# Reordered sums of squares, expert counts ahead of positions, a folding behind the choice, and a result stored in eight chunks

## The diff under test

The mid-layer norms start TensorE's group with the sum of chunks 0 to 5, whose adds each run one chunk further ahead, and end it with chunk 7. The first norm of layer 1 has no vector adds: TensorE multiplies all eight squares. The counts get a bank of their own (bank 0) and stand ahead of the positions (bank 3); VectorE copies the counts aside. The third folding of layer 0's gap stands behind the choice of experts. The result is stored by eight DMAs, each released by its chunk's residual add.

```diff
@@ -309,6 +309,7 @@
         key, at_extra, nextra, incl = (moe(NE, of=1) for _ in range(4))
         unit_and_cap = moe(2 * NE, of=1)
         at_unit, cap = unit_and_cap[:, 0:NE], unit_and_cap[:, NE:2 * NE]
+        counts = moe(NE, of=1)
         place_i = ib("place_i", [P, 3, NT * TOPK], I32)
         unit_k, row_k, gate_k = (moe(NT * TOPK, of=1) for _ in range(3))
         unit_gate = ib("unit_gate", [P, NUX], F32)
@@ -528,7 +529,7 @@
         last_rows_ready = sem("rows_of_the_last_pair_ready")
         first_acc_in = sem("first_sums_of_tokens_in")
         acc_in = [sem(f"sums_of_tokens_in{t}") for t in range(NT)]
-        y_ready = sem("y_ready")
+        y_ready = sem("chunk_of_y_ready")
         y_stored = sem("y_stored")
 
         block = ctx.enter_context(nc.Block())
@@ -668,9 +669,10 @@
                         sp.wait_ge(h_read, 1).then_inc(h_read, -1)
                     load_down(job_down(x), expert("w_down", slice(r, r + 1)))
             sums_back()
-            sp.wait_ge(y_ready, 1).then_inc(y_ready, -1)
-            sp.dma_start(O["yT"], xT[:, :, :]).then_inc(y_stored, 16)
-            sp.wait_ge(y_stored, 16)
+            for c in range(KC):
+                sp.wait_ge(y_ready, 1).then_inc(y_ready, -1)
+                sp.dma_start(O["yT"][:, c, :], xT[:, c, :]).then_inc(y_stored, 16)
+            sp.wait_ge(y_stored, 16 * KC)
 
 
         @block.gpsimd
@@ -833,6 +835,24 @@
                     return mm(o[:, 0:T], c_("ones"), sq[:, 0, :], False, True, True)
                 group(a, squares)
 
+            def mean_square_behind_output():
+                def squares(o):
+                    pe.wait_ge(sq_sum_ready, 1).then_inc(sq_sum_ready, -1)
+                    mm(o[:, 0:T], c_("ones"), sq[:, 0, :], True, False)
+                    for c in range(SUMMED, KC):
+                        pe.wait_ge(late_sq_ready, 1).then_inc(late_sq_ready, -1)
+                        last = mm(o[:, 0:T], c_("ones"), sq[:, c, :], False, c == KC - 1, c == KC - 1)
+                    return last
+                group(a, squares)
+
+            def mean_square_behind_experts():
+                def squares(o):
+                    for c in range(KC):
+                        pe.wait_ge(late_sq_ready, 1).then_inc(late_sq_ready, -1)
+                        last = mm(o[:, 0:T], c_("ones"), sq[:, c, :], c == 0, c == KC - 1, c == KC - 1)
+                    return last
+                group(a, squares)
+
             def wview(w, c=KC):
                 return w[:, 0:c * (SLOT // c)].rearrange("p (c n) -> p c n", c=c)
 
@@ -940,7 +960,7 @@
 
 
                 if l > 0:
-                    mean_square()
+                    mean_square_behind_experts()
                 if l == 0:
                     mod_block()
                     mean_square()
@@ -1159,7 +1179,7 @@
                     group(v, lambda o: out_chunk(o, c, w))
                     if c % 4 == 3:
                         release.append(freed[s])
-                mean_square()
+                mean_square_behind_output()
                 for _ in range(2):
                     mod_block()
                 mod_turned(mod_pair[0])
@@ -1191,13 +1211,14 @@
                 for i in range(3):
                     tokens_turned(i)
                 pe.wait_ge(chosen_ready, 1).then_inc(chosen_ready, -1)
+                pe.wait_ge(vfree[0], 1).then_inc(vfree[0], -1)
+                run(vb[0][:, 0:NE], [(c_("ones"), chosen[:, u, :]) for u in range(NT)])
+                run(vb[0][0:NE, P:P + 2], [(chosen[:, u, :], c_("ones")[:, 0:2]) for u in range(NT)]).then_inc(vfull[0], 1)
                 pe.wait_ge(vfree[3], 1).then_inc(vfree[3], -1)
-                o = vb[3]
                 for t in range(NT):
-                    run(o[:, NE * t:NE * t + NE],
-                        [(c_("ones"), chosen[:, u, :]) for u in range(t)] + [(c_("before"), chosen[:, t, :])])
-                run(o[:, NE * NT:NE * NT + NE], [(c_("ones"), chosen[:, u, :]) for u in range(NT)])
-                run(o[0:NE, P:P + 2], [(chosen[:, u, :], c_("ones")[:, 0:2]) for u in range(NT)]).then_inc(vfull[3], 1)
+                    last = run(vb[3][:, NE * t:NE * t + NE],
+                               [(c_("ones"), chosen[:, u, :]) for u in range(t)] + [(c_("before"), chosen[:, t, :])])
+                last.then_inc(vfull[3], 1)
                 tokens_turned(3)
                 pe.wait_ge(rank_hot_ready, 1).then_inc(rank_hot_ready, -1)
                 pe.wait_ge(vfree[2], 1).then_inc(vfree[2], -1)
@@ -1390,10 +1411,10 @@
                 if l > 0:
                     late_params()
 
-                def squares():
+                def squares(summed=SUMMED):
                     for c in range(KC):
                         act.wait_ge(x_ready, 1).then_inc(x_ready, -1)
-                        f(sq[:, c, :], xT[:, c, :], ACT.Square).then_inc(sq_ready if c < SUMMED else late_sq_ready, 1)
+                        f(sq[:, c, :], xT[:, c, :], ACT.Square).then_inc(sq_ready if c < summed else late_sq_ready, 1)
 
                 def root():
 
@@ -1411,7 +1432,7 @@
                     empty(lambda o: f(rows, o[:, :], ACT.Copy))
                     tell(mod_rows_ready)
 
-                squares()
+                squares(SUMMED if l == 0 else 0)
                 if l == 0:
                     mod_row(mod_pair[0])
                 root()
@@ -2019,7 +2040,7 @@
                 tell(merged_ready)
                 scales(1)
 
-                def residual(s, take=empty, squared=True):
+                def residual(s, take=empty, squared=True, done=x_ready):
 
                     for c in range(KC):
                         def add(o):
@@ -2028,9 +2049,9 @@
                             return vec.scalar_tensor_tensor(xT[:, c, P:T], o[:, P:T], mT[:, l, s, c, 1:2], xT[:, c, P:T],
                                                             ALU.mult, ALU.add)
                         take(add)
-                        tell(x_ready)
-                        if squared and c > KC - SUMMED:
-                            sum_squares(c + SUMMED - KC)
+                        tell(done)
+                        if squared and 1 < c <= SUMMED:
+                            sum_squares(c - 1)
 
                 residual(2)
                 inverse_root()
@@ -2039,27 +2060,27 @@
                     modulated(*m)
                 vec.memset(sbr[:, :, :], NEG)
                 settle()
+                dve.wait_ge(sc_ready, 1).then_inc(sc_ready, -1)
+                vec.tensor_tensor(sbr[:, :, 0:NE], sc[:, :, :], s_("brout").unsqueeze(1).to_broadcast([P, NT, NE]), ALU.add)
+                settle()
+                for t in range(NT):
+                    vec.max(top8[:, t, :], sbr[:, t, :])
+                settle()
+                vec.memset(top8[:, :, TOPK:8], NEG)
+                settle()
+                for t in range(NT):
+                    vec.match_replace(rep[:, t, :], top8[:, t, :], sbr[:, t, :], -3e38)
+                settle()
+                vec.tensor_scalar(chosen[:, :, :], rep[:, :, 0:NE], -2e30, None, ALU.is_lt)
+                tell(chosen_ready)
                 for m in GAP_MODS[l][2:]:
                     modulated(*m)
-                dve.wait_ge(sc_ready, 1).then_inc(sc_ready, -1)
-                vec.tensor_tensor(sbr[:, :, 0:NE], sc[:, :, :], s_("brout").unsqueeze(1).to_broadcast([P, NT, NE]), ALU.add)
-                settle()
-                for t in range(NT):
-                    vec.max(top8[:, t, :], sbr[:, t, :])
-                settle()
-                vec.memset(top8[:, :, TOPK:8], NEG)
-                settle()
-                for t in range(NT):
-                    vec.match_replace(rep[:, t, :], top8[:, t, :], sbr[:, t, :], -3e38)
-                settle()
-                vec.tensor_scalar(chosen[:, :, :], rep[:, :, 0:NE], -2e30, None, ALU.is_lt)
-                tell(chosen_ready)
-                dve.wait_ge(vfull[3], 1).then_inc(vfull[3], -1)
+                dve.wait_ge(vfull[0], 1).then_inc(vfull[0], -1)
                 pos = vb[3][:, 0:NT * NE].rearrange("p (a b) -> p a b", b=NE)
-                cnt = vb[3][:, NT * NE:NT * NE + NE]
+                cnt = vb[0][:, 0:NE]
                 experts, numbers = slice(0, NE), c_("jobs")[0:NE, 0:NE]
                 vec.scalar_tensor_tensor(key[experts, :], cnt[experts, :], float(NE), numbers, ALU.mult, ALU.subtract)
-                vec.scalar_tensor_tensor(key_of, vb[3][experts, P:P + 1], float(NE), c_("token")[experts, 0:1], ALU.mult, ALU.subtract)
+                vec.scalar_tensor_tensor(key_of, vb[0][experts, P:P + 1], float(NE), c_("token")[experts, 0:1], ALU.mult, ALU.subtract)
                 settle()
                 vec.tensor_scalar(above, key[experts, :], float(FAR), key_of, ALU.add, ALU.is_gt)
                 settle()
@@ -2067,6 +2088,7 @@
                 settle()
                 vec.tensor_scalar(at_rank, numbers, rank_of, None, ALU.is_equal)
                 tell(rank_hot_ready)
```

(17 more changed lines are left out.)

## The computation

```python
def trunk_layer(x, cvec, lw, lb, ctx):
    sh1, sc1, g1, sh2, sc2, g2 = modulation(cvec, lw['w_mod'], lw['b_mod'])
    h = rms_norm(x, lw['norm1_g']) * (1 + sc1) + sh1
...
    x = x + g1 * (merged @ lw['w_out'])
    h2 = rms_norm(x, lw['norm2_g']) * (1 + sc2) + sh2
    x = x + g2 * moe(h2, ...)

def rms_norm(x, g):
    xf = x.astype(F32)
    y = xf * lax.rsqrt(jnp.mean(xf * xf, axis=-1, keepdims=True) + EPS)
    return (y * g.astype(F32)).astype(x.dtype)

def moe(h, w_router, b_router, ...):
    scores = jax.nn.sigmoid(jnp.einsum('nd,de->ne', tok, w_router))
    _, idx = lax.top_k(scores + b_router.astype(F32), TOP_K)
...
```

## Where the time went without the edit

| what | us |
|---|---|
| time, median of 3 runs | 1727.32 (1727.23 to 1728.61) |
| span of the profiled execution | 1724.8 |
| TensorE products busy in it | 1575.4 (91%) |
| VectorE busy | 538.9 (31%) |
| ScalarE busy | 406.6 (24%) |

### Its profile

The page is one execution under the profiler, slowest core; times in us unless marked ns, Lnnn a source line. Parts: engine busy times, 40 slices in busy tenths (PEclk is TensorE's granted clock), DMA queues, the critical chain, the costliest instruction groups (busy, mean ns, idle before and its releaser), DMA issues. The chain is left out here.

```text
span 1724.8 us, 25566 instructions
## 1 busy us (share of the span) xinstructions
PE 1575.4 (91%) x8696; PEld 948.9 (55%) x8696; DVE 538.9 (31%) x1335; ACT 406.6 (24%) x879; POOL 217.5 (13%) x178
## 2 busy tenths in 40 slices
PE   5999999999999988898779999999999899878896
PEld 2665656655555555455346656566555555545554
DVE  3056754311134111111251556542111431111114
ACT  3143335510131111111131333453001311111110
POOL 0003200000001132232100032000000012232320
PEclk8999999999999999999979999999999899999999
DMA  9613345442437999999974034416144199999994
GB/s 360 254 61 98 66 142 193 157 152 98 146 122 287 338 382 387 356 376 391 378 281 136 26 98 99 141 68 208 49 146 148 40 359 361 389 371 351 383 382 166
DMA packets 166652, 385.76 MB, mean 224 GB/s; under 512 B 20988, under 2 KB 58876, under 8 KB 166016
## 3 DMA queue, kind: packets, MB, share of 16 engines
q1 hardware_dynamic: 143024, 340.28, 53.3%
q0 software_dynamic: 16992, 24.96, 5.9%
q10 hardware_dynamic: 6512, 18.90, 3.0%
HBM read 375.42 MB, written 31.98 MB: 236 GB/s over the span
## 5 line engine op out<-in xcount | busy, mean ns | idle before, releaser
L790 PE MATMUL ab<-hT,slot 128*128 128x384 f32 x1344 | 452.9, 493 | 9.7 <-PEq L818 6.2
L790 PEld LDWEIGHTS ab<-hT,slot 128*128 128x128 f32 x1344 | 256.2, 192 | 192.6 <-issue 24.3
L790 PE MATMUL vb<-slot,arena 128*64 128x256 f32 x2560 | 305.9, 393 | 60.5 <-PEq L841 60.5
L790 PEld LDWEIGHTS vb<-slot,arena 128*64 128x64 f32 x2560 | 203.6, 141 | 145.7 <-issue 81.1
L691 POOL DMA_INDIRECT expert_sums<-arena,sum_index x72 | 112.9, 1568 | 364.3 <-POOLq L690 194.7
L2172 DVE SCALAR_TENSOR_TENSOR arena<-vb,unit_gate,arena 128x128 f32<-128x128 f32 x80 | 28.0, 351 | 379.4 <-DVEq L2171 379.4
L790 PE MATMUL ab<-slot,hT 128*128 128x384 f32 (+1 forms) x384 | 118.1, 463 | 0.0
L790 PE MATMUL vb<-nat,arena 128*64 128x512 f32 (+2 forms) x464 | 107.7, 529 | 1.8 <-PEq L966 1.2
L1461 ACT ACTIVATE con<-ab,sm 128x384 f32<-128x384 f32 x64 | 37.3, 582 | 281.2 <-ACTq L1355 281.0
L790 PE MATMUL vb<-yT,slot 128*128 128x384 f32 x288 | 103.2, 487 | 0.0
L824 PEld LDWEIGHTS ab<-con,arena 128*128 128x128 f32 x532 | 59.0, 142 | 77.9 <-issue 76.7
(11 more groups left out here) (274 smaller groups left out, 1459.2 us busy)
## 6 DMA issues: line engine op xcount, KB each, us to landing
slot<-in_w_up SPq DMA_DIRECT2D x64, 2048.0 KB
slot<-in_w_mod SPq DMA_DIRECT2D x24, 2048.0 KB
slot<-in_w_mgate SPq DMA_DIRECT2D x32, 1024.0 KB
nat<-in_w_down SPq DMA_DIRECT2D x32, 1024.0 KB, 16.9
slot<-in_w_in SPq DMA_DIRECT2D x10, 2048.0 KB
arena<-in_w_down SPq DMA_DIRECT2D x16, 1024.0 KB, 19.1
hT<-in_w_down SPq DMA_DIRECT2D x16, 1024.0 KB, 20.2
slot<-in_w_out SPq DMA_DIRECT2D x4, 2048.0 KB
```

The costliest lines, as they stand in the source:

```text
L790: i = nc.tensor.matmul(out, lhsT, rhs, start=start, stop=stop, skip_group_check=True)
```

## Expected

Serial chains where TensorE or the DMA queues wait for a short result were taken as the bound. Gains of 3.0 + 3.4 + 1.3 + 2.2 + 0.7 = 10.6 us, less 1 us, gave 1717.7 us, between 1714.5 and 1722.0.

## Measured

The kernel now needs 0.54% less time.

The changed kernel takes 1717.51 us, the median of 9 runs (1713.56 to 1726.36), against 1727.32 us before: 9.8 us less. The ratio is 0.9946, with a 95% interval of 0.9931 to 0.9961. The forecast was 1717.7 us.

A forecast was written before the change was run, and what follows sets the result against it.

The forecast's parts named there:

- The store: End of the kernel: with chunked stores only 0.2 MB is outstanding behind the last issue, 3.0 us saved.
- The middle norms: Norm in mid-layer: one product of 0.64 us leaves the path behind the last square, twice, 1.3 us saved.
- The first norm of layer 1: Norm opening layer 1: TensorE starts its eight products at 877.2 and ends near 882.3 at full clock, 3.4 us saved.
- The ranking and the folding: Choice of experts: first expert load 1.1 us earlier, twice, 2.2 us; folding behind the choice some 0.7 us in layer 0.
- The deduction: Whole kernel: 1 us taken off the summed gains of 10.6 us for what later waits swallow.

## Review

### Why the total was right and its largest term was not

The main cause of the 9.8 us is four short serial chains, each shortened at its own place, that add up. Each part alone, put into the kernel before, gave a ratio of 0.9988 (store), 0.9982 (first norm of layer 1), 0.9980 (counts and folding) and 0.9988 (middle norms), together 0.62%, against 0.54% for the whole. Read from event to event over all traces, the stretches shrink by 3.3, 1.3, 3.6 and 1.3 us, 9.5 us together; the stages of the experts behind them became neither shorter nor longer by more than traces of one code differ.

- **The store.** Forecast: 3.0 us, as only the last chunk is outstanding behind the last add. Right, and 3.3 us were measured: the end came 5.75 us behind the last residual add before and 2.4 us with chunks, in the kernel with the store alone too. The issues of the eight DMAs took 7.26 us from first to last and kept pace with the adds, 0.99 us apart. The Trainium skill, page "DMA: Bandwidth & Descriptors", section "Anatomy of one DMA — SWDGE (gpsimd) path", puts the fixed part of a DMA from GpSimd at about 2.0 us; no run here shows that path for a store, as SyncE issues these.
- **The middle norms.** Forecast: one product of 0.64 us off the path in each layer. Right: ScalarE's wait ahead of the root fell from 1.80 to 1.16 us in both.
- **The first norm of layer 1.** Forecast: 3.4 us, since TensorE could start its eight products as soon as it was free, and at full clock. This step failed: the traces with the change took 14.12, 12.51 and 12.52 us from the first add to the root, against 14.03 to 14.54 before, a mean gain of 1.3 us and not 3.4. Two things were overlooked. The group writes a bank of the same ring as the residual sums, and the bank whose turn it was is freed only by the seventh chunk's add: TensorE stood still for 1.66 us. And behind that pause the products ran in one of three traces at half clock at first, 7.01 instead of 5.40 us. With the ring begun two banks further on, so that the fifth add frees the bank, the same stretch took 10.72 us and the kernel 1714.02 us: the forecast 3.4 us were there, behind a bank.
- **The ranking and the folding.** Forecast: 2.9 us, 1.8 in layer 0 with the folding and 1.1 in layer 1. Measured from the root to the first expert load: 2.8 and 0.8 us, by means that traces of one code spread about by up to 2.5 us. The mechanism held, with VectorE waiting 1.55 us for TensorE to do the positions and a turning. The 2.8 us of layer 0 mix clocks: of the traces with the old code one had its group of 18 product instructions at full clock (2.17 us) and three at half (4.02 us), of those with the new code two had theirs at full clock and one at half. Compared at a like clock the gain was 1.9 us at full (23.17 to 21.3 us) and 1.7 us at half (25.1 to 25.7 against 23.74), the size that was forecast. In layer 1 it was 1.2 us at full clock (22.27 to 21.04 us, one trace of each), near the 1.1 of the forecast, and some 0.5 us by the means of the other traces. Whether the change itself makes full clock likelier there, so few traces can't say.
- **The deduction.** 1 us was taken off for gains that later waits would swallow. The traces neither show such a loss nor exclude it: from the first expert load to the residual adds it took 344.5 to 349.9 us with the old code and 347.1 to 348.9 with the new in layer 0, and 334.4 to 336.2 against 334.5 to 337.1 in layer 1, by means 0.6 us longer each, inside the spread. With a DMA share of 0.97 in these stages before and after, that fits the forecast that they start earlier and stay as long.

So by the means 2.1 us too much for one norm stood against 0.7 too little for the ranking, 0.3 too little for the store and a deduction of 1 us that may not have been needed. That the total was nearly exact is in good part luck. That an earlier load brings the end of the stage forward by as much is not shown by itself: in the changed kernel with the positions' products moved behind the ranking product the load came 1.1 to 1.3 us earlier, the shared expert's products 1.0 us later in layer 1, and the kernel took 1721.27 us, no less than the changed kernel's 1717.51. The cause of that stays open.

### What to carry to other kernels

When work is moved earlier on an engine, check not only that its inputs are ready and the engine is free, but who frees the buffer or bank that it writes: a ring shared with other work can bind it to the last of that work, and moving the ring's start is a small edit. Short serial chains at the seams between long stages added up here, so list them all and price each from event to event. Compare traces at a like clock: the ranking of layer 0 took 23.17 to 25.69 us with the very same code, a wider spread than the 1.7 to 1.9 us that the change brought there, and the two profiled spans differed by 0.7 us where the medians differ by 9.8.

### What the runs showed of the hardware

The executions of one kernel differ in TensorE's mean granted clock, and the time often goes with it: the changed kernel took 1723.09 to 1726.36 us in the runs at 0.968 and 0.969, and 1713.56 to 1714.79 us in three at 0.976 and 0.977. It is not a fixed relation: the kernel before took 1727.56 us in one run at 0.966 and 1731.07 us in another at 0.971. Where the clock falls in a seam differs although the instructions are the same. This is the view of busy times over the same 8 us of layer 0's router and choice (the third number from the right is the clock), of the kernel before and of the one with only the store changed:

```profile
515.00:523.00 8.00, 5.48 (x45) 5.01 (x44) 1.73 (x13) 2.91 (x6) 0.00 (x0) 1.00 0.00 1
```

```profile
515.00:523.00 8.00, 7.79 (x38) 7.42 (x38) 1.73 (x13) 2.04 (x4) 0.00 (x0) 0.52 0.00 1
```

1.00 is 2.4 GHz, and 0.52 is nearly all at 1.2 GHz. At the lower level TensorE looks busier, 7.79 us of 8, and does less. The Trainium skill, page "TensorE: Matmul & The Clock Gate", section "Part 1: The HAM clock gate (the "warmup" mystery)", calls the number of slow matmuls run-variable, 6, 11 or 14 in one kernel. These traces agree: the group of eight squares ran its 16 instructions in 5.40 us in the traces of two kernels and in 7.01 us in that of a third, behind the same pause of 1.65 us.
